# Gathering token rows as three 16-bit parts in a two-layer diffusion block, and one tile turned after a product

**Profile.** How to read it: one execution, slowest core, us unless ns; L and a number is a source line. 1 busy time by engine, 2 the same in 40 slices (tenths; PEclk the granted TensorE clock), 3 DMA queues, 4 the chain that set the end, 5 groups by cost and what they waited for, 6 DMA issues and landing times. The chain is left out here.

```text
span 1903.3 us, 40150 instructions
## 1 busy us (share of the span) xinstructions
PE 1717.1 (90%) x12249; PEld 726.7 (38%) x12250; DVE 836.3 (44%) x2833; ACT 597.9 (31%) x1246; POOL 241.8 (13%) x251
## 2 busy tenths in 40 slices
PE   5999889888989999898998799879789999999996
PEld 4544654432323333233333255544423333333332
DVE  2254683464544555544453727564322223222222
ACT  2142372222333333333333324243122222232222
POOL 0002210102222222222221000230000000000000
PEclk9999899999999999999999999979899999999999
DMA  9314710547999999998996932651589999999992
GB/s 343 110 66 142 302 69 1 199 177 289 405 410 413 404 411 390 413 408 342 386 356 226 406 107 81 227 217 48 211 326 414 394 367 414 414 413 413 414 388 86
DMA packets 155292, 552.20 MB, mean 290 GB/s; under 512 B 20840, under 2 KB 25676, under 8 KB 138328
## 3 DMA queue, kind: packets, MB, share of 16 engines
q1 hardware_dynamic: 132704, 507.10, 67.9%
q0 software_dynamic: 15824, 42.18, 5.9%
q10 hardware_dynamic: 6696, 1.98, 0.4%
HBM read 535.59 MB, written 24.25 MB: 294 GB/s over the span
## 5 line engine op out<-in xcount | busy, mean ns | idle before, releaser
L1449 PE MATMUL bank<-arena 128*32 128x512 f32 x4064 | 498.2, 608 | 34.1 <-issue 18.2
L1474 PE MATMUL bank<-arena 128*32 128x512 f32 x2032 | 252.2, 607 | 24.8 <-issue 23.0
L1449 PEld LDWEIGHTS bank<-arena 128*32 128x32 f32 x4064 | 110.6, 110 | 242.0 <-issue 223.7
L2138 DVE TENSOR_TENSOR arena<-arena,bank 64x512 f32<-64x512 f32 x127 | 86.5, 681 | 162.6 <-ACT arena L1025 160.6
L2083 DVE COPY arena<-arena 128x12 bf16 (+1 forms) x260 | 51.1, 197 | 242.8 <-issue 242.8
L1048 ACT ACTIVATE arena<-bank 128x128 f32<-128x128 f32 x127 | 35.3, 278 | 368.1 <-PE bank L1515 368.1
L1060 ACT ACTIVATE arena<-bank 128x512 f32<-128x512 f32 x127 | 75.9, 597 | 226.3 <-PE bank L1474 226.3
L768 POOL DMA_INDIRECT yrows<-arena x80 | 81.1, 1014 | 416.5 <-ACT arena L1060 416.5
L1183 PE MATMUL bank<-arena 128*128 128x512 f32 (+2 forms) x320 | 115.3, 523 | 1.4 <-DVE arena L1759 1.4
L1474 PEld LDWEIGHTS bank<-arena 128*32 128x32 f32 x2032 | 57.2, 109 | 151.6 <-issue 147.7
L1439 PEld LDWEIGHTS bank<-arena 128*128 128x128 f32 x508 | 71.3, 210 | 108.8 <-issue 103.5
(11 more groups left out here) (349 smaller groups left out, 1998.2 us busy)
## 6 DMA issues: line engine op xcount, KB each, us to landing
arena<-in_exp_w_gate SPq DMA_DIRECT2D x128, 1024.0 KB, 9.9
arena<-in_exp_w_up SPq DMA_DIRECT2D x128, 1024.0 KB, 13.2
arena<-in_exp_w_down SPq DMA_DIRECT2D x128, 1024.0 KB
arena<-in_w_ada SPq DMA_DIRECT2D x10, 3072.0 KB, 12.6
arena<-in_w_ada SPq DMA_DIRECT2D x8, 2048.0 KB, 13.9
arena<-in_w_in SPq DMA_DIRECT2D x8, 2048.0 KB, 9.5
arena<-yrows SPq DMA_DIRECT2D x16, 1024.0 KB, 18.2
arena<-in_w_out SPq DMA_DIRECT2D x4, 2048.0 KB, 10.4
```

Source lines behind the costliest of these rows:

```text
L1449: ins = pe.matmul(bank[0][r:r + UNIT, :], XGT[:, c, hh, un, :], wv[un][:, :, hh, c, :], start=(c == 0), stop=(c == 3))
L1474: ins = pe.matmul(bank[2][r:r + UNIT, :], HIDT[:, c, UNIT * un:UNIT * un + UNIT], wv[un][:, c, cg * 512:(cg + 1) * 512], start=(c == 0), s ...
L2138: dve.tensor_tensor(HL[0:64, :], HL[0:64, :], bank[0][0:64, :], ALU.add).then_inc(v_gu, 1)
```

**Old kernel.**

| what | value |
|---|---|
| median of 3 runs | 1908.33 us (1907.04 to 1908.81) |
| profiled execution | 1905.12 us, span 1903.3 us |
| TensorE products busy | 1717.1 us (90%) |
| VectorE busy | 836.3 us (44%) |
| ScalarE busy | 597.9 us (31%) |
| the gather's products (L1432) | 376 instructions in 47 calls, 91.8 us busy |
| expert up products of both layers (L1449) | 4064 instructions, 498.2 us busy |
| HBM over the span | 294 GB/s |

**Task.**

```python
def routed_experts(h, expert_idx, expert_w, w_gate, w_up, w_down):
    # assignments sorted by expert; every block of rows goes through its own expert,
    # is weighted and summed back per token
    ...
for l in range(DEPTH):                    # DEPTH = 2
    with_ctx = l < DEPTH - 1              # the last layer drops the context rows
    ...
    x_c, x_l = token_mixing(...)
    x_c, x_l = channel_mixing(x_c, x_l, ...)   # adaLN, RMSNorm, router, top-8 of 64 experts of hidden 256
return x_l
```

**Patch.**

`HM` is split into three bfloat16 parts `HP[0..2]`: ScalarE rounds the rows to 16 bits (`part(0)`), VectorE subtracts that from `HM` in place, ScalarE rounds the rest, and so on once more. The parts lie where context rows of the stream and modulation rows are no longer read. The one-hot matrix, still written as float32, is read as bfloat16 by its upper halves (`OHFB[..., 1]`), and the gather becomes twelve 16-bit products in place of four float32 ones, accumulated in the same bank. At the end of layer one, the third tile is turned after the last read-back product and no longer before it. Three semaphores are shared or dropped.

```diff
--- before.py
+++ after.py
@@ -202,6 +202,7 @@
         SILC = at(rMisc + 272, 8, 2)
 
         YS = at(rPROJ, NT, DM)
+        HP = [at16(rX, 2, DM), at16(rX + DM, 2, DM), at16(rMOD + 4096, 2, DM)]
         o = rPROJ + 4096
         SC = at(o, NT, NE); o += 256
         BI = at(o, NT, NE); o += 256
@@ -225,7 +226,8 @@
         WSUM = at(o, NT); o += 4
         EB = at(o, 2); o += 2
         OH = at16(o, NT, SLOTS)
-        OHF = at(o, 2, SLOTS); o += 128
+        OHF = at(o, 2, SLOTS)
+        OHFB = at16(o, 2, SLOTS, 2); o += 128
         KVW = at(o, 2, NE, 2); o += 256
         XG = [at(o + 512 * k, 512) for k in range(2)]; o += 1024
         HIDB = at(o, 256); o += 256
...
@@ -422,6 +422,9 @@
         sp_nad3 = sem("sp_nad3")
         sp_nad = sp_first + [sp_nad3]
         sp_nz = sem("sp_nz")
+        sp_out = sp_nz
+        a_hp = a_dg
+        v_hp = v_kd
         nums = [s.num for s in sems]
         assert nums == list(range(nums[0], nums[0] + len(nums)))
         all_sems = range(nums[0], nums[-1] + 1)
@@ -993,6 +996,13 @@
                     act.activation(SSTD[:, t:t + 1], SS[:, t:t + 1], ACT.Sqrt, bias=EPSC, scale=1.0 / DM).then_inc(a_ss, 1)
                 out_of_transposes(8, TS)
 
+                def part(j):
+                    for i in range(2):
+                        act.wait_ge(*((v_h, NT + i + 1) if j == 0 else (v_hp, 2 * (j - 1) + i + 1)))
+                        act.activation(HP[j][:, i, :], HM[:, i, :], ACT.Copy).then_inc(a_hp, 1)
+
+                if last:
+                    part(0)
                 act.wait_ge(pe_rt, 1)
                 act.activation(SGT[0:64, K0:], bank[0][0:64, K0:], ACT.Sigmoid).then_inc(a_rt, 1)
                 for k in range(2):
@@ -1000,6 +1010,10 @@
                     if k:
                         act.wait_ge(v_shm, k)
                     act.activation(SHS[:, K0:], bank[2 + 2 * k][:, K0:], ACT.Silu).then_inc(a_sh, 1)
+                    if last and k == 0:
+                        part(1)
+                if last:
+                    part(2)
                 if not last:
                     row_params(l + 1)
                 for j in range(0 if last else 2 * NTS):
@@ -1428,9 +1442,10 @@
                             ins = pe.matmul(META[SLOTS * h:SLOTS * h + SLOTS], OHF[:, i, :], KVPW[:, i, :], start=(i == 0), stop=(i == 1))
                     ins.then_inc(pe_meta, 1)
                     for i in range(2):
-                        for h in range(2):
-                            ins = pe.matmul(bank[4][SLOTS * h:SLOTS * h + SLOTS, :], OHF[:, i, :], HM[:, i, h * 512:(h + 1) * 512],
-                                            start=(i == 0), stop=(i == 1))
+                        for j in range(3):
+                            for h in range(2):
+                                ins = pe.matmul(bank[4][SLOTS * h:SLOTS * h + SLOTS, :], OHFB[:, i, :, 1], HP[j][:, i, h * 512:(h + 1) * 512],
+                                                start=(i == 0 and j == 0), stop=(i == 1 and j == 2))
                     ins.then_inc(pe_gx, 1)
 
                 def turn_tokens(par, val):
@@ -1516,6 +1531,7 @@
                     ins.then_inc(pe_h, 1)
 
                 if last:
+                    pe.wait_ge(a_hp, 6)
                     pick_and_gather(1)
                 else:
                     meta(1, None)
@@ -1696,8 +1712,9 @@
                             ins = pe.matmul(bank[2 * (i % 2) + hf][:, :], DG[:, TS[i], k, :], YK[n % NYK][:, 1, hf * 512:(hf + 1) * 512],
                                             start=(k == 0), stop=(k == KV_DVE - 1))
                         ins.then_inc(pe_kd, 1)
-                        if i and k == 2:
+                        if 0 < i < NTS - 1 and k == 2:
                             turn_next(i - 1)
+                    turn_next(NT - 2)
                     pe.wait_ge(sp_nz, 32)
                     pe.wait_ge(v_yk, NTS - 1)
                     project_next(0)
...
@@ -1993,6 +2010,11 @@
                 if last:
                     for i in range(2):
                         link(dve.tensor_scalar(IOTA2[:, i, :], IOTA, float(P * (T0 + i) + 1), None, ALU.add))
+                if last:
+                    for i in range(2):
+                        dve.wait_ge(a_hp, i + 1)
+                        dve.wait_ge(pe_tr, 8 + 2 * i + 2)
+                        dve.tensor_tensor(HM[:, i, :], HM[:, i, :], HP[0][:, i, :], ALU.subtract).then_inc(v_hp, 1)
                 dve.wait_ge(pe_rtt, 1)
                 sc, bi, sel, gr, ci, gg = (v[:, T0:] for v in (SC, BI, SEL, GR, CI, GG))
                 dve.tensor_copy(sc, bank[1][:, 64 * T0:256].rearrange("p (t e) -> p t e", t=NTS)).then_inc(v_sc, 1)
@@ -2022,6 +2044,10 @@
 
                 link(dve.tensor_tensor(sc, sc, sel, ALU.mult))
                 dve.tensor_copy(SELB[:, T0:], sel).then_inc(v_sel, 1)
+                if last:
+                    for i in range(2):
+                        dve.wait_ge(a_hp, i + 3)
+                        dve.tensor_tensor(HM[:, i, :], HM[:, i, :], HP[1][:, i, :], ALU.subtract).then_inc(v_hp, 1)
 
                 def shared(k):
```

More of the change, by code:

```diff
@@ L292, in build @@
         sp_go = sem("sp_go")
-        sp_out = sem("sp_out")
         act_par = sem("act_par")
@@ L377, in build @@
         v_m64 = sem("v_m64")
-        v_pc = sem("v_pc")
         v_pcl = sem("v_pcl")
@@ L1761, in _ @@
                 dve.wait_ge(act_par, PARAMS)
-                dve.tensor_scalar(NSINK, SINK, -1.0, None, ALU.mult).then_inc(v_pc, 1)
+                dve.tensor_scalar(NSINK, SINK, -1.0, None, ALU.mult)
                 dve.wait_ge(a_pj, 4)
```

**Forecast.** TensorE was taken to bind the second layer's expert loop, 10.64 us a step, 47 times. 1908.3 - 17.5 (gather 21.6 less 4 for DMA) - 3 (order) + 0.5 (splitting) gave about 1888 us, range 1881 to 1899.

**After the run.** The kernel now needs 0.68% less time.

| what | before | after |
|---|---|---|
| median | 1908.81 us (1900.55 to 1918.77, 13 runs) | 1895.28 us (1891.19 to 1902.96, 13 runs) |
| profiled execution | 1905.12 us, span 1903.3 us | 1897.98 us, span 1896.1 us |
| TensorE products busy | 1717.1 us | 1697.6 us |

The ratio is 0.9932 with a 95% interval of 0.9913 to 0.995: the change takes 9.5 to 16.6 us off, 13.0 us in the middle. The forecast of 1888 us had 20 us. One kernel's executions differ by up to 18 us here, so a difference of the two profiled executions (7.1 us) is not the result.

A forecast was written before the change was run, and what follows sets the result against it.

The forecast's parts named there:

- The gather's price: Second layer's expert loop: twelve 16-bit products take 1.39 us, not 1.85; 0.46 us a step, 21.6 us over 47 steps.
- The rival: Gather: twelve short products run in series, 2.77 us, 0.92 us more a step, about 1949 us; chance of slower 0.08.
- The part that DMA takes back: Second layer's expert loop: quicker steps outrun weight transfers at 413 to 414 GB/s, TensorE waits; 4 us off, leaving 17.5.
- The order at the end of layer one: Product before the tile's turning: VectorE's 3.48 us wait goes, small projections then bind a little; 3 us gained.
- The splitting: Second layer's routing: four VectorE subtractions of about 1.22 us and six ScalarE copies, in idle time and waits; 0.5 us charged.

**Why the prediction was right in direction, and a third of the gain it forecast did not come.**

The kernel became 13.0 us faster (ratio 0.9932, interval 0.9913 to 0.995), to 1895.28 us, inside the forecast range of 1881 to 1899 us but 7 us above the forecast of 1888. Main cause of the gain: the gather of the second layer, run as twelve 16-bit products in place of four float32 ones, takes 1.39 us and not 1.85 us in a step, and there are 47. With the gather's change alone and the old order at the end of layer one the kernel took 1897.06 us, 12.4 us less than before, which is the whole change within its error. Main cause of what is missing: in the second half of the loop (the run of expert steps, from the first gather to the last) the weights already came at 414 GB/s, the highest rate that whole slices of the trace hold, and the quicker loop asked for more. It lost 9.3 us to this where the forecast had 4 us.

- **The gather's price: right.** The forecast was 1.39 us from 1.85 us, by counting one pass of 512 columns for a 16-bit instruction, two for a float32 one, and two column halves at a time. The trace shows 1549.11 to 1550.50 us, 1.39 us, and a step of 10.19 us in place of 10.64 us. The rival, that the short products would not run two at a time and would cost 2.77 us, did not come.
- **The part that DMA takes back: right in kind, mis-sized.** The forecast let DMA take back 4 us, a figure chosen without a row for it. It is 9.3 us. With half of each expert's down weights left out of the transfers, the changed kernel's loop took 473.0 us in place of 482.3 us, and the kernel 1884.86 us in place of 1895.28 us; the same cut in the kernel before changed nothing (1908.07 us against 1909.09 us in the same comparison). With all bytes TensorE stood idle for 8.35 us between 1420 and 1820 us at 412 to 414 GB/s; with fewer bytes for none, at 352 to 354 GB/s. The number was there to be worked out: the loop moved 398 GB/s from 1420 to 1620 us and 414 GB/s from 1620 to 1820 us before, where its steps took 10.64 us. Steps of 10.19 us ask for 4.4% more, 416 and 432 GB/s. In the second window the rate can't follow, so by this estimate, worked out afterwards, the 8.5 us that its 200 us would shrink by (200 less 200 x 10.19 / 10.64) are lost. TensorE stood idle for 7.23 us of them there; weights that lay ready in the slots can have covered little. The page "DMA: Bandwidth & Descriptors" of the Trainium skill, section "Where 436 GB/s comes from", puts the ceiling of a core's ports at 435 GB/s and the limit of HBM for one core, which it says binds in such transfers, at about 358 GB/s. The plateau of this trace, 413 to 415 GB/s with one core at work, lies between the two, so the trace does not agree with the second, and the measured plateau is what decided.
- **The order at the end of layer one: wrong, 3 us forecast, about none measured.** Here the third tile is turned after the last read-back product and no longer before it, so that VectorE gets the product sooner. The step that failed is "With the product first this wait goes; the small projections behind then bind a little, so 3 us." VectorE's wait of 3.48 us did go. But ScalarE, still copying the third tile, began the square of the last one at 1096.91 us, 2.7 us behind the start of the addition where before it was 1.3 us, so VectorE's chain was ahead by 1.9 us only (1102.94 against 1104.83 us), and TensorE did not take even that: its 48 small projection instructions took 12 to 13.5 us in the three traces with the new order and 9.0 to 10.6 us in the three with the old, while the granted clock stayed at 0.50 (1.2 GHz) for all but their last 1 to 2.5 us. In the changed kernel they held TensorE until the last tile was turned at 1107.65 us, 1.6 us later than before (1106.06). With the new order put alone into the kernel before it took 1908.09 us, ratio 1.0004 (0.9981 to 1.0027). That interval alone would let 3 us in, but the stretch from VectorE's last multiply-add to the last projection has 15.8 to 17.5 us with the new order and 15.9 to 17.4 us with the old.
- **The splitting: right that it hides, and 0.5 us too dear.** Making the three 16-bit parts adds four subtractions on VectorE and six copies on ScalarE, for which the forecast charged 0.5 us. Two of the subtractions fell into idle time, the other two shortened a wait from 3.53 to 1.32 us. Without the new order, the stretch from the second layer's last norm to the first gather was 31.9 us against 31.8 us before. In the two traces that have both parts of the change this stretch is 33.1 us (1339.07 to 1372.2) and 33.2 us, as the router's product ran at 1.2 GHz for nearly all of its time (granted clock 0.54, 6.6 us in place of 5.1 to 5.3 us). With either part of the change alone it was 5.2 us. Whether the two together cause this or where the clock happened to stand is open; no run separates the two.

The sum with the measured terms: 21.9 us of the gather (the loop of the kernel before less that of the changed one, 494.9 less 473.0 us, both with fewer bytes), less 9.3 us lost to the rate of the weights, nothing for the order and nothing for the splitting, is 12.6 us. Measured were 13.0 us, with an interval of 9.5 to 16.6 us, so the open 1.3 us of the router's product are neither shown nor excluded by it.

**What to carry to other kernels.**

Before pricing a saving in a loop that streams weights, multiply the loop's transfer rate by old step over new step, window by window, and compare with the highest rate that the trace holds over a whole slice: where it goes above, expect to lose that share of the saving, as here (432 GB/s asked, 414 had), even if no engine waits for a transfer today. A float32 one-hot gather in three 16-bit parts took three quarters of its time here (1.39 against 1.85 us), and the splitting cost nothing as it lay in idle time. Taking away one engine's wait may bring nothing if another engine is close behind and then runs its products at a lowered clock: look at who else would be last.

**What the runs showed of the hardware that was not expected.**

- With the third tile turned last, TensorE kept 1.2 GHz for 10 to 13 us on end in all three traces, while the profile called it busy throughout (4.00 of 4.00 us in the windows from 1096 to 1104 us). Its work there was 24 float32 products of 8 and 264 columns. In the old order four instructions of 512 columns ran ahead of them, and the clock was back at 2.4 GHz for part of the time. Whether those are the reason is open.
- The kernel before ran with no wait of TensorE and with 414 GB/s from 1620 to 1820 us: two resources at their limits at once, which looks in the waits as if only one was. Cutting the bytes of its experts by a sixth changed its time by less than the measurement shows (ratio 1.0000, 0.9981 to 1.0019).
- The weight loads of the twelve 16-bit products hid as those of float32 did: 24 instructions in 1.39 us, 0.058 us each.
